# Three of six feed-forward down blocks as seven products instead of eight

## The edit

In the blocks that begin at chunks 6, 10 and 14 the down product is split into 2 by 2 blocks: rows are the first and last 384 tokens, inner blocks are chunks c and c+2 against c+1 and c+3, columns are the two halves of 512. It is then done with seven products of 384 tokens by 256 inner by 512 columns (`MIXES`), each three tiles of six matmuls, instead of the eight that the 12 tiles by 12 matmuls amount to. The results of several products are chained in the same PSUM bank, and VectorE adds a bank to `y` after each product. The sums of the weight blocks (T1 to T4) are formed from two groups of four loaded units: ScalarE copies B12 into PSUM banks 4 and 5, VectorE does the differences there. Seven units a block are split, before four; B11, B12, B21 and B22 are loaded twice for this. The sums of hidden blocks (S1 to S4) are made by VectorE, their high parts by ScalarE; the low parts of S3 and S4 are GpSimd's. S2 lies over `g_pre` and `g_post`, the raw S3 over `rope`, and so the loads of these rows and of `rope` are moved to later places. The other blocks are done as before.

```diff
+MIXED = (6, 10, 14)
...
+                if c0 in MIXED:
+                    MIX_NO[len(SLOT)] = len(MIX_NO)
+                    AUX.add(len(SLOT))
+                    turn = group([("mix", b, c0, w) for w in ("B12", "B21", "B11", "T2")])
+                    MIX_NO[len(SLOT)] = len(MIX_NO)
+                    turn = group([("mix", b, c0, w) for w in ("T1", "T3", "B22", "T4")])
+                    continue
...
+MIXES = (("A12", "B21", (0, 1, 2), True, 0, 0), ("A11", "B11", (0, 1, 2), True, 0, 0),
+         ("S2", "T2", (0, 1, 2), False, 0, 1), ("S1", "T1", (3, 6, 7), True, 3, 1),
+         ("S3", "T3", (0, 1, 2), False, 3, 1), ("S4", "B22", (3, 6, 7), False, 0, 1),
+         ("A22", "T4", (0, 1, 2), False, 3, 0))
...
+MIX_SUMS_BEHIND = {(0, 0): (1,), (0, 1): (2,), (0, 2): (3,), (1, 0): (4,), (2, 0): (5,)}
...
     def plan():
+    def mixes(b, n):
+        c0 = FFN_BLOCKS[n][0]
+        for i, (_, w, *_) in enumerate(MIXES):
+            u = UNIT["mix", b, c0, w]
+            for t in range(3):
+                d = len(s.d)
+                s.d[b, n, i, t] = d
+                s.weights(until=u)
+                s.add(1.37, "mix", b, n, i, t, d)
+                if t == 2:
+                    s.free(u, "out", d + 1)
+                for part in MIX_SUMS_BEHIND.get((i, t), ()):
+                    s.add(0, "mix_sum", b, c0 + 2, part)
+                s.weights()
 
...
+                    if mixed(c):
+                        for part in range(4) if c == c0 else (0,):
+                            s.add(0, "mix_sum", b, c, part)
+                if mixed(c0):
+                    mixes(b, n)
...
+        mix_bytes = 2 * 2 * HALF * 4
+        mix_at = {"A11": spot["hid"], "A12": spot["hid"] + mix_bytes, "A22": spot["hid"] + 2 * mix_bytes,
+                  "S1": spot["hid"] + 3 * mix_bytes, "S2": spot["g_pre"]}
+        mix = {n: over(f"mix_{n}", [P, 2, 2, HALF], at, F32R) for n, at in mix_at.items()}
+        raw_mix = {n: over(f"raw_mix_{n}", [P, 2, 2, HALF], at) for n, at in mix_at.items()}
+        mix["S3"], mix["S4"] = mix["A11"], mix["A12"]
+        raw_s3 = over("raw_s3", [P, 2, HALF], spot["rope"])
+        raw_s4 = [over("raw_s4", [P, HALF], spot["g_pre"] + mix_bytes), r_sum]
...
 # GpSimd
+                elif kind == "mix_sum" and at[2] > 3:
+                    b, c, part = at
+                    no, n = mix_no(b, c), FFN_BLOCKS.index((block_start(c), 4))
+                    pool.wait_ge(out_full, work.d[b, n, part - 4, 2] + 1)
+                    if part == 4:
+                        for e in range(2):
+                            pool.wait_ge(mix_hi, 7 * no + 5 + e)
+                            pool.tensor_tensor(mix["S4"][:, 1, e, :], raw_s4[e][:, :], mix["S4"][:, 0, e, :].bitcast(F32),
+                                               ALU.subtract).then_inc(mix_late, 1)
+                    else:
+                        pool.wait_ge(mix_hi, 7 * no + 7)
+                        pool.tensor_tensor(mix["S3"][:, 1], raw_s3[:, :, :], mix["S3"][:, 0].bitcast(F32), ALU.subtract
+                                           ).then_inc(mix_late, 1)
...
 # TensorE
+            def mix_product(b, n, i, t, d):
+                c0 = FFN_BLOCKS[n][0]
+                no, p = mix_no(b, c0), work.pairs[b, c0 + 2, 1] // 2
+                a, w, banks, first, _, _ = MIXES[i]
+                u = UNIT["mix", b, c0, w]
+                if t == 0:
+                    pe.wait_ge(w_split, SPLITS[u])
+                    if a[0] == "A":
+                        pe.wait_ge(pair_done, work.lows[p] + {"A12": 1, "A11": 2, "A22": 3}[a])
+                    elif a in ("S2", "S1"):
+                        pe.wait_ge(mix_lo, 4 * no + {"S2": 3, "S1": 4}[a])
+                    else:
+                        pe.wait_ge(mix_late, 3 * no + {"S4": 2, "S3": 3}[a])
+                before_ = {1: 0, 2: 1, 4: 2, 5: 3, 6: 4}.get(i)
+                if before_ is not None:
+                    pe.wait_ge(y_done, work.d[b, n, before_, t] + 1)
+                for e in range(2):
+                    mm = mm3(ps[:, banks[t], :], [mix[a][:, j, e, toks(t)] for j in range(2)], unit(u, e * WIDE, WIDE),
+                             first and e == 0, e == 1, chained=i > 0)
                 mm.then_inc(out_full, 1)
 
...
 # ScalarE
+            def mix_sums(u):
+                b12 = u if u in AUX else u + 1
+                act.wait_ge(w_loaded[SLOT[b12]], 16 * LOADS[b12])
+                b, c0 = next((at[1], at[2]) for at, i in UNIT.items() if i == u)
+                n = FFN_BLOCKS.index((c0, 4))
+                if u not in AUX:
+                    act.wait_ge(mix_w, 7 * (MIX_NO[u] // 2) + 2)
+                elif FFN_BLOCKS[n - 1][0] in MIXED:
+                    act.wait_ge(mix_w, 7 * (MIX_NO[u] // 2))
+                else:
+                    act.wait_ge(y_done, work.d[b, n - 1, TILES - 1, 1] + 1)
+                act.activation(mix_place(), w_stage[:, SLOT[b12], :], ACT.Copy).then_inc(mix_copied, 1)
...
+            def mix_sum(b, c, part):
+                no, e = mix_no(b, c), hid_chunk(c) // 2
+                if part == 0:
+                    act.wait_ge(mix_raw, 10 * no + 5 * e + 2)
+                    act.activation(mix["S2"][:, 0, e, :], gates[3], ACT.Copy).then_inc(mix_hi, 1)
+                    act.wait_ge(mix_raw, 10 * no + 5 * e + 3)
+                    act.activation(mix["S1"][:, 0, e, :], ps[:, 7, 0:HALF], ACT.Copy).then_inc(mix_hi, 1)
+                elif part > 3:
+                    n = FFN_BLOCKS.index((block_start(c), 4))
+                    act.wait_ge(out_full, work.d[b, n, part - 4, 2] + 1)
+                    act.wait_ge(mix_raw, 10 * no + 10)
+                    if part == 4:
+                        for e in range(2):
+                            act.activation(mix["S4"][:, 0, e, :], raw_s4[e][:, :], ACT.Copy).then_inc(mix_hi, 1)
+                    else:
+                        act.activation(mix["S3"][:, 0], raw_s3[:, :, :], ACT.Copy).then_inc(mix_hi, 1)
...
 # VectorE
+            def mix_sums(u):
+                n, slots = 7 * (MIX_NO[u] // 2), [w_stage[:, SLOT[u + i], :] for i in range(4)]
+                dve.wait_ge(mix_copied, MIX_NO[u] + 1)
+                for i in (2, 3) if u in AUX else (0, 2, 3):
+                    dve.wait_ge(w_loaded[SLOT[u + i]], 16 * LOADS[u + i])
+                if u in AUX:
+                    _, _, b11, b22 = slots
+                    dve.tensor_tensor(mix_place(), mix_place(), b11, ALU.subtract).then_inc(mix_w, 1)
+                    dve.wait_ge(mix_w, n + 1)
+                    dve.tensor_tensor(b22, b22, mix_place(), ALU.subtract).then_inc(mix_w, 1)
+                else:
+                    b11, b12, b22, b21 = slots
+                    dve.tensor_tensor(b12, b22, mix_place(), ALU.subtract).then_inc(mix_w, 1)
+                    dve.tensor_tensor(mix_place(), mix_place(), b11, ALU.subtract).then_inc(mix_w, 1)
+                    dve.wait_ge(mix_w, n + 4)
+                    dve.tensor_copy(b11, mix_place()).then_inc(mix_w, 1)
+                    dve.tensor_tensor(mix_place(), b22, mix_place(), ALU.subtract).then_inc(mix_w, 1)
+                    dve.wait_ge(mix_w, n + 6)
+                    dve.tensor_tensor(b21, b21, mix_place(), ALU.subtract).then_inc(mix_w, 1)
...
+            def mix_sum(b, c, part):
+                no, e = mix_no(b, c), hid_chunk(c) // 2
+                raw, hi = 10 * no + 5 * e, 7 * no + 2 * e
+                p12, p11, p22 = (ps[:, k, 0:HALF] for k in (6, 7, 3))
+                if part == 0:
+                    dve.wait_ge(pair_prod, 4 * (work.pairs[b, c, 1] // 2) + 4)
+                    dve.wait_ge(mix_raw, raw + 1)
+                    dve.tensor_tensor(gates[3], p22, raw_s3[:, e, :], ALU.subtract).then_inc(mix_raw, 1)
+                    dve.wait_ge(mix_raw, raw + 2)
+                    dve.tensor_tensor(p11, p11, gates[3], ALU.add).then_inc(mix_raw, 1)
+                    dve.tensor_tensor(raw_s4[e][:, :], p12, gates[3], ALU.subtract).then_inc(mix_raw, 1)
+                elif part == 1:
+                    mixed_low(b, c, 3)
+                elif part == 2:
+                    dve.tensor_tensor(p22, p22, raw_s3[:, e, :], ALU.subtract).then_inc(mix_raw, 1)
+                    dve.wait_ge(mix_raw, raw + 5)
+                    dve.wait_ge(mix_hi, hi + 1)
+                    dve.tensor_tensor(mix["S2"][:, 1, e, :], p22, mix["S2"][:, 0, e, :].bitcast(F32), ALU.subtract
+                                      ).then_inc(mix_lo, 1)
+                elif part == 3:
+                    dve.wait_ge(mix_hi, hi + 2)
+                    dve.tensor_tensor(mix["S1"][:, 1, e, :], p11, mix["S1"][:, 0, e, :].bitcast(F32), ALU.subtract
+                                      ).then_inc(mix_lo, 1)
...
+            def mix_out(b, n, i, t, d):
+                _, _, banks, _, row, h = MIXES[i]
+                dst = y[:, row + t, half_row(h)]
+                dve.wait_ge(out_full, d + 1)
```

(143 more changed lines are left out.)

10 lines of the change are left out of this document (6 added, 4 removed).

## The program it belongs to

```python
D_MODEL, D_FF = 1024, 2816
def swiglu(x, w_gate, w_up, w_down):
    return (jax.nn.silu(x @ w_gate) * (x @ w_up)) @ w_down
...
x = x + FFN_RESIDUAL_WEIGHT * rms_norm(swiglu(rms_norm(x, pre1), wg1, wu1, wd1), post1)
x = x + rms_norm(mixer_fn(rms_norm(x, mix_pre_g), *mixer_params), mix_post_g)
x = x + FFN_RESIDUAL_WEIGHT * rms_norm(swiglu(rms_norm(x, pre2), wg2, wu2, wd2), post2)
```

## The kernel as it stood

| what | value |
| --- | --- |
| time, median of 3 runs | 2707.0 us |
| span of the profiled execution | 2705.6 us |
| TensorE (PE) busy | 2659.2 us, 98% |
| weight load (PEld) busy | 2477.3 us, 92% |
| VectorE (DVE) busy | 1400.8 us, 52% |
| ScalarE (ACT) busy | 951.9 us, 35% |
| GpSimd (POOL) busy | 1575.1 us, 58% |
| granted TensorE clock, mean | 0.998 |
| HBM read, written | 193.62 MB, 12.58 MB |

### Profiler output for the unedited kernel

The page is one execution under the profiler, slowest core; times in us unless marked ns, Lnnn a source line. Parts: engine busy times, 40 slices in busy tenths (PEclk is TensorE's granted clock), DMA queues, the critical chain, the costliest instruction groups (busy, mean ns, idle before and its releaser), DMA issues.

```text
span 2705.6 us, 36753 instructions
## 1 busy us (share of the span) xinstructions
PE 2659.2 (98%) x14476; PEld 2477.3 (92%) x14476; DVE 1400.8 (52%) x2546; ACT 951.9 (35%) x1580; POOL 1575.1 (58%) x852
## 2 busy tenths in 40 slices
PE   8999999999999999999999999999999999999998
PEld 8899999899879899999899999998899798999998
DVE  5643333679866543333764333337766576433335
ACT  4232332444343232232432322244344342323323
POOL 2576866768443585686536865684211325767665
PEclk9999999999999999999999999999999999999999
DMA  3222221323313121222321221241001222222213
GB/s 134 78 71 65 77 83 58 109 96 99 120 55 115 59 77 55 70 78 78 133 86 63 78 78 55 71 140 68 11 23 32 71 85 72 71 71 77 80 55 125
DMA packets 61946, 211.01 MB, mean 78 GB/s; under 512 B 8016, under 2 KB 11600, under 8 KB 61776
## 3 DMA queue, kind: packets, MB, share of 16 engines
q1 hardware_dynamic: 54384, 185.95, 20.8%
q10 hardware_dynamic: 7392, 22.71, 2.2%
HBM read 193.62 MB, written 12.58 MB: 76 GB/s over the span
## 4 chain that ended last, share of the span: by engine, by line
PE 84%; DVE 11%; issue 2%; ACT 1%; POOL 1%; DMA 1%; ACTq 0%; SPq 0%; DVEq 0%; POOLq 0%
PE ps L1109 27%; PE ps L1111 27%; PE ps L1110 27%; DVE raw_sum L1822 2%; DVE sum L1822 1%; DVE y L1829 1%; DVE x L1840 1%; PE ps L1226 1%; PE ps L1383 1%; DVE y L1846 1%; DVE ps L1962 1%; PE ps L1240 1%; DVE pair L1720 1%; POOL pacc L1096 0%; DVE xn L1893 0%
## 5 line engine op out<-in xcount | busy, mean ns | idle before, releaser
L1056 POOL TENSOR_TENSOR w_lo<-w_stage,w_hi 128x1024 fp32r<-128x1024 f32 (+1 forms) x455 | 1018.6, 2267 | 589.7 <-ACT w_hi L1445 583.6
L1109 PE MATMUL ps<-xn,w_hi 128*128 128x384 f32 x1920 | 644.3, 336 | 2.5 <-issue 1.6
L1110 PE MATMUL ps<-xn,w_hi 128*128 128x384 f32 x1920 | 642.5, 335 | 0.0
L1111 PE MATMUL ps<-xn,w_lo 128*128 128x384 f32 x1920 | 642.1, 334 | 0.0
L1445 ACT ACTIVATE w_hi<-w_stage 128x1024 fp32r<-128x1024 f32 (+1 forms) x455 | 436.4, 983 | 98.1 <-POOL w_stage L1067 54.7
L1109 PE MATMUL ps<-w_hi,hid 128*128 128x512 f32 x1056 | 412.7, 391 | 4.9 <-DVE y L1834 3.4
L1111 PE MATMUL ps<-w_hi,hid 128*128 128x512 f32 x1056 | 411.5, 390 | 0.0
L1110 PE MATMUL ps<-w_lo,hid 128*128 128x512 f32 x1056 | 411.3, 390 | 0.0
L1829 DVE TENSOR_TENSOR y<-y,ps 128x512 f32<-128x512 f32 x276 | 188.4, 686 | 343.6 <-PE ps L1111 343.3
L1109 PEld LDWEIGHTS ps<-xn,w_hi 128*128 128x128 f32 x1920 | 360.8, 188 | 5.8 <-issue 5.1
L1110 PEld LDWEIGHTS ps<-xn,w_hi 128*128 128x128 f32 x1920 | 360.8, 188 | 0.8
(11 more groups left out here) (219 smaller groups left out, 3872.1 us busy)
## 6 DMA issues: line engine op xcount, KB each, us to landing
w_stage<-weights SPq DMA_DIRECT2D x311, 512.0 KB, 3.7
x_kept<-x ACTq DMA_DIRECT2D x18, 512.0 KB, 2.6
x<-x_kept ACTq DMA_DIRECT2D x18, 512.0 KB, 7.6
g_pre<-rows SPq DMA_DIRECT2D x7, 512.0 KB, 5.4
spread_w<-spread_in SPq DMA_DIRECT2D x6, 576.0 KB, 6.5
late_spread_w<-spread_in SPq DMA_DIRECT2D x6, 576.0 KB, 6.5
x<-x_in SPq DMA_DIRECT2D x6, 512.0 KB, 8.1
g_post<-rows SPq DMA_DIRECT2D x6, 512.0 KB, 5.5
```

Of the source, the lines that this page charges most:

```text
L1056: pool.tensor_tensor(w_lo[:, s, 0:n], w_stage[:, s, 0:n], w_hi[:, s, 0:n].bitcast(F32), ALU.subtract).then_inc(w_split, 1)
L1109: pe.matmul(out, a[0], m[0], start=start, stop=False)
L1110: pe.matmul(out, a[0], m[1], start=False, stop=False)
L1111: return pe.matmul(out, a[1], m[0], start=False, stop=stop)
```

## Measured

Run time went up by 3.2%.

The changed kernel took 2792.8 us (median of 4 runs, 2789.4 to 2800.9) against 2706.9 us, a ratio of 1.0318 with a 95% interval of 1.0302 to 1.0334: 86 us slower. The direction was as forecast; the size was not, and 2792.8 lies outside the range of 2690 to 2765.

What follows compares the result with a forecast made beforehand. TensorE was taken to bound the kernel; some 6.5 us of waits against 4.1 us of matmuls saved gave 2.4 us a block, 29 us for twelve, so 2733 us, with a range of 2690 to 2765.

Steps and rivals of the forecast that it cites:

- a forecast of 6.5: In each changed block: TensorE's waits for T1 and B21 plus VectorE's and GpSimd's other work, some 6.5 us together.
- the half microsecond added for other work: Per block: VectorE's additional work around first products and GpSimd's seven splits before the next block's sums, perhaps half a microsecond.

## Review

### Why the direction was right and the size wrong

**What the change does to the time.** It is slower because TensorE, which bounds the kernel, waits twice in each of the twelve changed blocks for a weight unit that is late, and the granted clock falls behind those waits. The waits are 72.5 us, the lower clock some 40 us in the blocks (44.4 by the granted clock of stretches of 5 us, 38.5 by a run that kept TensorE busy), against 49 us of matmuls left out; another 14.8 us are lost outside the blocks, most of it where TensorE waits for VectorE at ends of sublayers. The waits alone outweigh the saving, so the direction doesn't hang on the clock: with idle matmuls in the waits, which held the clock, the kernel still took 2768.4 us. With the late units out of the way (VectorE's differences of the second weight group left out, one split moved up) the kernel took 2689.5 us, 0.75% faster than before the change, and a block 29.40 us instead of 38.47.

**Right: the saving.** The prediction took 18 matmuls of 0.227 us off each block, 49 us. Without the late units the blocks were 39.5 us shorter than before; 6.5 us of the rest were waits for the low part of A12, the hidden block of the first product, and some 3 us have no cause found.

**Right: the two waits and their causes.** It put the wait for T1, the weight unit of the fourth product, at 3.7 us, from an eviction, three VectorE operations of 1.2 us, ScalarE's 1.05 and GpSimd's 2.4, less the third product's 4.1. The trace has them one behind the other, 0.6 us for the eviction before the next begins, then 1.21, 1.15, 1.24, 1.07 and 2.38 us, and a wait of 3.77 us. It put the wait for B21, the first product's weight unit, at 2 to 3 us, since its split stands late in the list; it was 2.24. Together 6.0 us a block against a forecast of 6.5; the half microsecond added for other work didn't show. That B21's wait comes from its place in the list was shown by moving that one split: the twelve waits went and the kernel took 2761.2 us. That T1's comes from the differences was shown by the kernel without them: no wait of TensorE for a weight unit was left in its list of waits.

**Wrong: the sum took every matmul behind a wait at the full rate.** This is the step that failed: the prediction added up waits and matmuls of 0.227 us, and put the clock behind a wait at nothing. It cost 38.5 to 44.4 us. Behind the wait of 3.77 us matmuls started 0.43 us apart instead of 0.227, and the granted clock of that stretch was 0.50, that is 1.2 of 2.4 GHz. The clock was lowered behind all twelve waits for T1 and eight of the twelve for B21. With idle matmuls in both waits, and the units still late, the clock was 0.996 on average, a block took 35.26 us instead of 38.47, and the kernel 2768.4 us. The Trainium skill, in "TensorE: Matmul & The Clock Gate", section "What's actually happening", says that the clock follows how busy the engine has lately been, with 1.2 GHz as the level after idling; the trace agrees, 0.50 after 3.77 us without a matmul.

**Wrong: nothing was counted outside the blocks.** 14.8 us are lost there in the changed kernel, 11.6 of them in the last down blocks of three sublayers, which are computed as before; TensorE waits there for VectorE. The first of the three from its first matmul to its last, with the transposes among them (TensorE alone: busy, matmuls, granted clock, DMA share, GB/s): before the change, in the changed kernel, and in the changed kernel with idle matmuls in its waits for weight units:

```profile
502.63:540.76 38.13, 36.05 (x169) 1.00 0.20 82
517.30:559.36 42.06, 38.84 (x169) 0.92 0.28 107
512.30:554.19 41.89, 36.29 (x169) 1.00 0.28 110
```

The granted clock falls here too in the changed kernel, but that isn't what the stretch costs: with the clock at 1.00 it is 3.8 us longer than before just the same. In the changed kernel and its five variants the three stretches are 3.6 to 4.0 us longer each, whether the clock falls or not. The chain of waits leads through two operations on two elements, which held VectorE for 2.3 us each while GpSimd split weight units (timeline of the changed kernel, VectorE, then GpSimd):

```profile
535.25 2.31 DVE L1907 TENSOR_TENSOR pair<-pair 128x2 f32<-128x2 f32 x1
537.60 2.30 DVE L1909 TENSOR_TENSOR pair<-pair 128x2 f32<-128x2 f32 x1
...
535.15 4.72 POOL L1150 TENSOR_TENSOR w_lo<-w_stage,w_hi 128x1024 fp32r<-128x1024 f32 x2
```

The same two took 0.16 us each before the change; at the other two ends they take 2.3 us in the changed kernel as well. That they are the cause is read from the chain; no run took them away. The splits stand at other places of the list than before, which may be why they meet here; that was not tried. The cost outside the blocks was 14.8 to 30.7 us over the runs, and the rest of it stays open.

With the clock and this loss put in and the waits as measured, the sum is 2706.9 - 49 + 72.5 + 44.4 + 14.8 = 2789.6 us, against 2792.8.

**Right: the loads.** The prediction put the 25 MB of weights read twice at nothing. TensorE waited for no weight load, and ScalarE, which begins the splits, 16.8 us in all for loads, against 20.8 before.

### What to carry to other kernels

Price a new wait of the engine that bounds the kernel twice: the wait itself, and the clock behind it, which here added more than half again (38.5 to 44.4 us to 72.5). Before counting a matmul saving, follow each operand's last steps through the engines in the order of the list: here 7.8 us of VectorE, ScalarE and GpSimd work began when a product of 4.1 us was all that was left to cover it. Where TensorE must wait, idle matmuls can hold the clock: here it rose from 0.979 to 0.996 on average and the blocks became 38.5 us shorter. The next late unit can take the gain back: the kernel became only 24 us faster.

### What the runs showed of the hardware beyond that

- A VectorE difference of 1024 columns with both operands in SBUF took 2.07 us beside a GpSimd operation, one with an operand in PSUM 1.22. The Trainium skill, in "SBUF — State Buffer", section "Who interferes with whom", says that a VectorE instruction with two SBUF inputs contends with a GpSimd instruction that reads SBUF; the run agrees, and so do the two-element operations of 2.31 us instead of 0.16. Where VectorE's operation began first, GpSimd's was the longer one: the low part of a weight unit took 3.21 us instead of 2.38 beside a difference that kept its 1.21.
- The same wait didn't always cost the clock. With B21's split moved up and T1 formed first, TensorE waited 3.3 us before the fourth product in every block; six blocks took 33.0 us, the other six 34.5 to 35.8. What decides between them wasn't found.
